# Per-token sums of expert outputs: rows loaded rank by rank during the last scatters

### What is the reference?

```python
top_e = lax.top_k(jnp.where(expert_mask, biased, -jnp.inf), TOP_K)[1]
gates = jnp.take_along_axis(scores, top_e, axis=1)
gates = gates / jnp.sum(gates, axis=-1, keepdims=True) * ROUTED_SCALE
...
routed = jnp.zeros((n_tok, dm), jnp.float32).at[row_tok].add(
    yb.reshape(n_rows, dm).astype(jnp.float32) * row_gate[:, None])
shared = swiglu(h, sh_gate, sh_up, sh_down).astype(jnp.float32)
return (routed + shared).astype(h.dtype)
...
x = x + m_lat[5] * rms_norm(y[:bn * n_lat].reshape(bn, n_lat, dm), norm_g[i, 3])
```

### What was edited?

GpSimd counts a new semaphore `final` in the last four experts: it begins at 5, rises by one as the scatter of each of the experts 60 to 63 is issued, and by one as each of the two chains of scatters has landed. Since expert n is copied to its buffer only after the scatter of n - 2 has landed, the issue of expert 60 + k stands for the landing of expert 58 + k, and `final >= 6 * passes + k` for all rows of rank k.

In `merge`, only the three loads of the first tile use this: pair n (ranks 2n and 2n + 1) waits for rank 2n + 1. In `combine` the loads are by rank (512 KB each, 12 of them): the gate row and the loads wait until the second product of expert 61 is done, since the rows now go into the weight slots 0 and 1; then rank k of both tiles is loaded once its count is there. The sums go rank by rank over the two tiles, and both tiles are finished after all sums.

```diff
--- before.py
+++ after.py
@@ -1712,6 +1712,7 @@
     hf_done, y_done, gu_done, x_turned, y_out, pass_done = r.hf_done, r.y_done, r.gu_done, r.x_turned, r.y_out, r.pass_done
     h_turned, h_out = r.h_turned, r.h_out
     scattered = [q(f"{L}e_scattered{i}") for i in range(2)]
+    r.final = q(f"{L}e_final")
 
     pool_steps = q(f"{L}e_pool_steps")
 
@@ -1918,6 +1919,7 @@
                 y_copy(GI - 1, s)
 
     def gpsimd(pool):
+        pool.sem_inc(r.final, TOPK - 1)
         pool.wait_ge(r.cleared, 1)
         npass = pool.value_load(r.passes[0:1, 0:1], min_val=1, max_val=4)
         with pool.Fori(0, npass) as b:
@@ -1972,15 +1974,25 @@
                     gather(i + (s + AHEAD) // UNROLL, (s + AHEAD) % UNROLL)
             for n in range(NE - 2 * UNROLL, NE):
                 scatter(n // UNROLL, n % UNROLL)
+                if n >= NE - 4:
+
+                    pool.sem_inc(r.final, 1)
                 if n + AHEAD < NE:
                     gather((n + AHEAD) // UNROLL, (n + AHEAD) % UNROLL)
 
             for i in range(2):
                 pool.wait_ge(scattered[i], (b * (NE // 2) + NE // 2) * 16)
+                pool.sem_inc(r.final, 1)
             pool.sem_inc(pass_done, 1)
         pool.sem_inc(r.all_scattered, 1)
 
     return Programs(sync, tensor, vector, scalar, gpsimd)
+
+
+def wait_rows(eng, r, npass, k):
+
+
+    eng.wait_ge(r.final, npass * TOPK + k)
 
 
 def merge(ctx, nc, m, io, r):
@@ -2014,8 +2026,9 @@
             attention_load(sp, m, io, c)
         for s in range(2):
             sp.dma_start(mrow[16 * s:16 * s + 16, :], m.MOD[1, s, 0:2, :].rearrange("i (k p) -> (i k) p", p=P)).then_inc(mod_in, 16)
-        sp.wait_ge(r.all_scattered, 1)
         for n in range(PAIRS):
+            if n < NP:
+                wait_rows(sp, r, npass, 2 * n + 1)
             if n == NP:
                 for s in range(2):
                     sp.dma_start(G[:, s, :], m.MOD[0, s, 5, :].partition_broadcast(P)).then_inc(gate_in, 16)
@@ -2136,28 +2149,28 @@
         return ctx.enter_context(nc.sbuf_tensor(f"{L}c_{name}", shape, dt))
 
 
-    SLOTS = 3
-    rows = [m.W[:, i, :].rearrange("p (k d) -> p k d", k=TOPK) for i in (0, 1, 3)]
+    rows = [m.W[:, t, :].rearrange("p (k d) -> p k d", k=TOPK) for t in range(nt)]
     G = sb("G", [P, 2, D])
     junk = sb("junk", [P, D])
     ssq, std, rstd = (sb(n, [P, nt]) for n in ("ssq", "std", "rstd"))
     q = m.sem
     gate_in = q(f"{L}c_gate_in")
-    rows_in = [[q(f"{L}c_rows_in{i}_{k}") for k in range(TOPK // 2)] for i in range(SLOTS)]
+    rows_in = [[q(f"{L}c_rows_in{t}_{k}") for k in range(TOPK)] for t in range(nt)]
     added, summed, squared, std_done, rec_done, scaled, x_done, stored = (
         q(f"{L}c_{n}") for n in ("added", "summed", "squared", "std_done", "rec_done", "scaled", "x_done", "stored"))
     shared = r.shared
     streams = 2 if nt > 2 else 1
 
     def sync(sp):
+        npass = sp.value_load(r.passes[0:1, 0:1], min_val=1, max_val=4)
+
+        sp.wait_ge(r.y_done, npass * NE)
         for s in range(streams):
             sp.dma_start(G[:, s, :], m.MOD[r.layer, s, 5, :].partition_broadcast(P)).then_inc(gate_in, 16)
-        sp.wait_ge(r.all_scattered, 1)
-        for t in range(nt):
-            if t >= SLOTS:
-                sp.wait_ge(summed, t - SLOTS + 1)
-            for k in range(0, TOPK, 2):
-                sp.dma_start(rows[t % SLOTS][:, k:k + 2, :], m.Y6.rearrange("(k t) d -> t k d", k=TOPK)[t * P:(t + 1) * P, k:k + 2]).then_inc(rows_in[t % SLOTS][k // 2], 16)
+        for k in range(TOPK):
+            wait_rows(sp, r, npass, k)
+            for t in range(nt):
+                sp.dma_start(rows[t][:, k, :], m.Y6.rearrange("(k t) d -> t k d", k=TOPK)[t * P:(t + 1) * P, k]).then_inc(rows_in[t][k], 16)
         for t in range(nt):
             sp.wait_ge(x_done, t + 1)
             sp.dma_start(io["out"][0, t * P:(t + 1) * P, :], m.X[:, t, :]).then_inc(stored, 16)
@@ -2173,23 +2186,17 @@
             dve.wait_ge(scaled, t + 1)
             dve.tensor_tensor(m.X[:, t, :], m.X[:, t, :], acc, ALU.add).then_inc(x_done, 1)
 
-        n = 0
+        for k in range(TOPK):
+            for t in range(nt):
+                acc = shared[:, t * D:(t + 1) * D]
+                dve.wait_ge(rows_in[t][k], 16)
+                if k:
+                    dve.wait_ge(added, (k - 1) * nt + t + 1)
+                last = dve.scalar_tensor_tensor(acc, rows[t][:, k, :], r.gk[:, t, k:k + 1], acc, ALU.mult, ALU.add)
+                last.then_inc(added if k < TOPK - 1 else summed, 1)
+        dve.wait_ge(gate_in, 16 * streams)
         for t in range(nt):
-            acc = shared[:, t * D:(t + 1) * D]
-            for k in range(TOPK):
-                dve.wait_ge(rows_in[t % SLOTS][k // 2], 16 * (t // SLOTS + 1))
-                last = dve.scalar_tensor_tensor(acc, rows[t % SLOTS][:, k, :], r.gk[:, t, k:k + 1], acc, ALU.mult, ALU.add)
-                if k < TOPK - 1:
-                    last.then_inc(added, 1)
-                    n += 1
-                    dve.wait_ge(added, n)
-                else:
-                    last.then_inc(summed, 1)
-            if t == 0:
-                dve.wait_ge(gate_in, 16 * streams)
-            else:
-                finish(t - 1)
-        finish(nt - 1)
+            finish(t)
 
     def scalar(act):
         for t in range(nt):
```

### What did one profiled run look like?

How to read it: one execution, slowest core, us unless ns; L and a number is a source line. 1 busy time by engine, 2 the same in 40 slices (tenths; PEclk the granted TensorE clock), 3 DMA queues, 4 the chain that set the end, 5 groups by cost and what they waited for, 6 DMA issues and landing times. The chain is left out here.

```text
span 1894.4 us, 27647 instructions
## 1 busy us (share of the span) xinstructions
PE 1478.6 (78%) x7171; PEld 723.5 (38%) x7172; DVE 906.1 (48%) x1947; ACT 436.7 (23%) x890; POOL 356.5 (19%) x595
## 2 busy tenths in 40 slices
PE   5998888597998777787829998864877877878781
PEld 2334336243443333333304565542433333434330
DVE  1796254464654344544436126444544444444444
ACT  3022232121112122212214105421222222222221
POOL 0020024122222222222100000003322222222210
PEclk9999998798999888998968999987989889898895
DMA  9847745399999999999878200055999999999974
GB/s 345 320 156 302 262 152 212 121 372 382 385 375 379 390 384 368 376 347 387 311 288 299 89 0 23 1 227 208 391 398 404 403 392 377 370 401 393 379 285 161
DMA packets 124518, 559.50 MB, mean 295 GB/s; under 512 B 20592, under 2 KB 21920, under 8 KB 85038
## 3 DMA queue, kind: packets, MB, share of 16 engines
q1 hardware_dynamic: 102838, 515.40, 71.1%
q0 software_dynamic: 19200, 37.90, 6.1%
q10 hardware_dynamic: 2424, 5.53, 0.7%
HBM read 543.44 MB, written 32.10 MB: 304 GB/s over the span
## 5 line engine op out<-in xcount | busy, mean ns | idle before, releaser
L1760 PE MATMUL ps<-W,moe_xT 128*64 128x256 f32 x1984 | 277.7, 428 | 129.0 <-issue 90.6
L1760 PE MATMUL ps<-W,att_qT 128*64 128x256 f32 x1632 | 231.0, 433 | 100.2 <-issue 70.1
L1840 DVE STREAM_TRANSPOSE att_qT<-att_v 32x256 f32<-32x256 f32 x616 | 268.1, 435 | 63.1 <-issue 47.6
L1840 DVE STREAM_TRANSPOSE moe_xT<-moe_xg 32x256 f32<-32x256 f32 x528 | 229.7, 435 | 65.6 <-issue 52.1
L1760 PEld LDWEIGHTS ps<-W,moe_xT 128*64 128x64 f32 x1984 | 150.2, 152 | 258.6 <-issue 214.7
L1760 PEld LDWEIGHTS ps<-W,att_qT 128*64 128x64 f32 x1632 | 124.7, 154 | 207.6 <-issue 172.8
L1858 DVE TENSOR_TENSOR att_tmp<-att_tmp,ps 128x256 f32<-128x256 f32 x64 | 27.0, 422 | 240.3 <-ACT att_tmp L1880 240.1
L1858 DVE TENSOR_TENSOR moe_hf<-moe_sl,ps 128x256 f32<-128x256 f32 x64 | 27.0, 421 | 227.3 <-ACT moe_sl L1880 227.2
L1808 PE MATMUL ps<-W,moe_hfT 128*64 128x512 f32 x496 | 119.0, 601 | 3.0 <-issue 3.0
L1763 PE MATMUL ps<-W,att_qT 128*128 128x512 f32 x208 | 101.5, 634 | 23.9 <-issue 18.7
L1808 PE MATMUL ps<-W,att_pdT 128*64 128x512 f32 x408 | 97.1, 596 | 0.4 <-issue 0.3
(11 more groups left out here) (347 smaller groups left out, 1665.4 us busy)
## 6 DMA issues: line engine op xcount, KB each, us to landing
W<-in_moe_w_gate SPq DMA_DIRECT2D x128, 1024.0 KB, 13.2
W<-in_moe_w_up SPq DMA_DIRECT2D x128, 1024.0 KB, 25.6
W<-in_moe_w_down SPq DMA_DIRECT2D x128, 1024.0 KB, 21.1
W<-in_ada_w SPq DMA_DIRECT2D x48, 1024.0 KB, 6.5
W<-y_scratch SPq DMA_DIRECT2D x18, 1024.0 KB, 13.8
W<-in_da_w_qkv SPq DMA_DIRECT2D x6, 2048.0 KB, 10.3
W<-in_cf_w_in SPq DMA_DIRECT2D x3, 2048.0 KB, 24.2
W<-in_cf_w_out SPq DMA_DIRECT2D x1, 4096.0 KB, 13.6
```

Of the source, the lines that this page charges most:

```text
L1760: mm = pe.matmul(up_bank(s)[j * SMALL:(j + 1) * SMALL, :, 0:P], xT[:, s % 2, k, 0:SMALL], up_weights(s, k)[:, :, j * P:(j + 1) * P], start ...
L1840: last = dve.transpose(xT[p * BLK:(p + 1) * BLK, s % 2, :, t * BLK:(t + 1) * BLK], xg[t * BLK:(t + 1) * BLK, s, :].rearrange("t (k p) -> t ...
```

### What were the times without the change?

| | before |
|---|---|
| median of 3 runs | 1898.93 us (1898.47 to 1899.53) |
| profiled execution: its own time, its span | 1896.24 us, 1894.4 us |
| TensorE busy | 1478.6 us (78% of the span) |
| VectorE busy | 906.1 us (48%) |
| ScalarE, GpSimd busy | 436.7 us (23%), 356.5 us (19%) |
| mean DMA rate over the span | 295 GB/s |
| layer 0: last scatter issued, first and last sum of `merge` started | 967.2, 976.1 and 1023.3 us |
| layer 1: last scatter issued, first and last sum of `combine` started | 1860.9, 1869.6 and 1884.7 us |

### What was predicted before the run?

The prediction took both places to be bound by scatter, load and VectorE sum after the last expert. Savings of 9 us in layer 1 and 4 in layer 0 made 13, giving 1886.0 us, range 1882.0 to 1891.0.

### Did it help?

The kernel now needs 0.79% less time.

With the change the kernel takes 1883.35 us (median of 4 runs, 1881.65 to 1885.08), a ratio of 0.9921 to the kernel before (95% interval 0.9907 to 0.9935): 15 us less, between 12.3 and 17.7. Beside the experiments it was timed a second time, with 0.9931 (0.9915 to 0.9948), 13 us less. The profiled execution took 1884.13 us, with a span of 1882.4 us.

A forecast was written before the change was run, and what follows sets the result against it.

The forecast's parts named there:

- What bounds the end: In both layers, the way from the last expert's rows to their sum: scatter, load, VectorE; the experts are not sped.
- Layer 1's size: At the kernel's end, early loads and sums of ranks 0 to 2: end near 1885.3 us instead of 1894.4, about 9 saved.
- The forecast's own terms: After tile 0's last sum: square, table load and root 2.9 us, two finishes of 2.8 each, store 3.0.
- Layer 0's size: Tile 0's loads: pair 0 ahead (2.8 us), pair 1 about 2.5 us earlier; later pairs 3 to 5 sooner, taken as 4.
- The feared way to a slower kernel: Reads beside the last scatter delay rank 5 some 20 us instead of 3, both layers: about 1915 us; chance of slower 0.03.
- The sum: Whole kernel: 9 us from its end plus 4 us from layer 0 make 13 us saved.

### Why the total held while layer 0's share did not

**The main cause.** At the end of the kernel, half of the rows (ranks 0 to 2 of each token's six experts, 3 MB of 6) are loaded, and for the most part added, while the experts 62 and 63 are still at work. Ranks 3 and 4 (2 MB) are loaded while the last scatter is on its way, and only rank 5 (1 MB) behind its landing; before, all 6 MB were. From the issue of the last scatter to the end (the tail) it took 33.5 us before, and 22.6 and 22.9 us with the change. Three kernels take this apart. With the loads and sums by rank but nothing started early, the tail was 33.1 us: the order is worth half a microsecond. With ranks 0 to 2 early and ranks 3 to 5 held until every row had landed, it was 24.6 us: starting half of the rows early is worth 8.5 us. With ranks 3 and 4 going beside the last scatter as well, it was 22.6 to 23.7 us in four traces: another 0.9 to 2.0 us. The first two of these kernels have one trace each.

**What bounds the end (predicted: scatter, load, sum, in a row): right.** With the last layer put back to the old loads behind every scatter, the time came back too, to a ratio of 0.9994 (0.9980 to 1.0007). Nothing of the experts' own work had to become faster for the gain.

**Layer 1's size (predicted 9 us, measured about 10.5): a step too small.** The mean of four tails with the change is 23.1 us, and of the two with the old loads 33.6. The prediction let ranks 3 and 4 be issued 1.1 us behind the issue of the last scatter. In the trace the first of them goes out 0.03 us before GpSimd's record of that scatter begins, and all four are issued by 1.7 us after it. Tile 0's last sum ended 11.2 us after the scatter's issue instead of the forecast 12.6 (1871.05 against 1859.84 us), and 11.6 to 12.4 us after it in the three other traces with this end. Square, table load, root, the two finishes and the store took 11.3 to 11.4 us. The forecast's own terms for them (2.9, twice 2.8, and 3.0 us) make 11.5, though it put the end 11.8 us behind the sum.

**Layer 0's size (predicted 4 us, measured 1.8): this step failed.** The tail here, from the issue of the layer's last scatter to the second tile's first sum, was 19.2 and 19.5 us in the two traces without the change in layer 0, and 17.4 to 17.7 us in four with it. The forecast took 4 us, from 2.8 us for pair 0 (ranks 0 and 1) and an issue about 2.5 us earlier for pair 1 (ranks 2 and 3), as if the last scatter would land as before, after some 3.5 us. But the read of pair 1 (1 MB) was issued ahead of that scatter and ran beside it, and the scatter landed after about 7 us. Behind it waited not one rank but pair 2 (ranks 4 and 5), the gate rows and the nine loads of the other tiles, all in the sync engine's order. The DMA engines moved only half of what they do with loads queued, so nothing covered the delay. The stretches of the changed kernel from the scatter's issue show it; the columns are the stretch, its us, busy us (and instructions) of TensorE's matmuls, its weight loads, VectorE, ScalarE and GpSimd, TensorE's granted clock (0.50, its lower level of 1.2 GHz, with TensorE idle), the DMA engines' busy share, and GB/s:

```profile
969.00:976.40 7.40, 0.00 (x0) 0.00 (x0) 1.50 (x2) 0.00 (x0) 1.01 (x1) 0.50 0.68 199
976.40:980.00 3.60, 0.00 (x0) 0.00 (x0) 1.07 (x1) 0.00 (x0) 0.00 (x0) 0.50 0.79 241
...
980.00:990.00 10.00, 0.00 (x0) 0.00 (x0) 5.74 (x6) 2.73 (x4) 0.00 (x0) 0.50 1.03 397
```

During the scatter the transfers moved 199 GB/s, and 241 in the 3.6 us after it, against 397 once the loads were queued. With the reads beside the last scatters of both layers held until these had landed, the scatter here landed after 3.3 us and the tail was 16.7 us; with pair 1 alone held back it was 3.3 us again and 17.1 us, and the time was that of the change (1885.0 against 1884.8 us). So pair 0 alone gave 2.1 to 2.8 us, as forecast, and pair 1, forecast at about 2.5 us, gave nothing: by the tails it took 0.3 to 1.0 us of that away, little more than the 0.4 us by which the two kernels with the same layer 0 differ. What the early read of pair 1 gains it takes from the scatter.

**The feared way to a slower kernel (reads hold the last scatter's writes back): it did happen, in small.** In layer 1 the scatter took 3.08 us to land in all four kernels with no reads beside it, and 6.1 to 7.3 us in all four with ranks 3 and 4 beside it; the forecast gave 20 us for this case, and about 1915 us for the kernel, where 17 us more in both layers on 1886 make 1920. Part of the spread among these four is VectorE's doing: GpSimd's own instruction took 0.92 us where the scatter landed after 6.14 us, as it did without reads, and 1.09, 1.47 and 1.63 us, with sums beside it, where that took 6.48, 6.97 and 7.28 us. At the end of the kernel this did less harm than the early reads gained (a tail of 22.6 to 23.7 us against 24.6 without them), as the DMA worked on rows that were needed anyhow, and only rank 5, 1 MB, was left: its first half was in 3.7 us after the landing. The page DMA: Bandwidth & Descriptors of the Trainium skill (section on queues, rings and completion order) says that each DMA engine takes turns, packet by packet, between the queues that have work for it. A scatter that takes twice as long with a queue of loads beside it agrees with this.

**The sum.** By the tails the change is worth about 10.5 + 1.8 = 12.3 us, against the forecast of 9 + 4 = 13; the two misses nearly cancel. That the total came out was luck, and it is no proof of the parts. The timed difference was 15 us (12.3 to 17.7) at first and 13 us (9.9 to 16.1) the second time. What lies beyond 12.3 us is within the spread of single runs, whose expert stages differ by some us.

**What stays open.** The kernel with the reads beside both last scatters held back took 1889.6 us, though its tails are within 1 us, taken together, of the change's. In its trace the expert stages between the tails were 4 to 5 us longer than in those of the change, with the same instructions, and TensorE was busy there for 695.9 us against 691.9 and 686.5. From the issue of expert 60's scatter to that of the last, it took 24.1 us at a mean granted clock of 0.83, and the change 23.5 us at 0.90 and 20.2 us at 0.99. So the longer time goes with a lower clock ahead of the tail. What lowered the clock was not settled: the kernel before had 0.82 in that stretch (23.9 us), and the one with pair 1 alone held back 0.98 (19.9 us). Ranks 3 and 4 were never held back alone, so whether holding them has a part in it is not shown either.

### What carries over to other kernels?

A wait for "all rows have landed" in front of a long reload can be split when the index tells which rows can still be written: loading and adding the finished half during the last producers was worth 8.5 of the last 33 us here, while reordering alone was worth half a microsecond. Reads that were issued beside the last write lengthened it here, from 3.1 to between 6.1 and 7.3 us, so let only as much depend on it as the early reads leave over, and keep loads that everything else queues behind away from it. Judge such a change by its tail, from the last producer's issue to the consumer, when single runs spread by as much as the part in question.

### What did the hardware show that was not expected?

The signal that GpSimd gives behind a scatter in its program came ahead of GpSimd's record of that scatter. The loads that waited for it were issued at 1859.81 us in layer 1 and 968.84 us in layer 0, while GpSimd's records of the scatters, which are rough, begin at 1859.84 and 969.01 us. The lead was 0.03 us in all four traces with such loads in layer 1, and 0.17 or 0.18 us in all four with them in layer 0. An increment behind such an instruction in the program should thus not be taken to say that the transfer has begun; the rows that this change reads were all written two experts earlier.

VectorE's sums lengthen GpSimd's instructions. In the kernel with layer 0 alone put back to wait for every scatter, the copy of the scatter indices took 1.25 us beside a sum, and 0.18 us for the two scatters before and the one behind it:

```profile
1855.49 2.53 DVE L2195 SCALAR_TENSOR_TENSOR hT<-W,moe_gk,hT 128x1024 f32<-128x1024 f32 x2 [0.55 <-DMA W<-y_scratch]
1855.57 1.25 POOL L1962 COPY moe1e_isc<-moe1e_table 128x1 int32<-128x1 int32 x1 [5.18 <-ACT moe_y L1896]
...
1860.83 0.18 POOL L1962 COPY moe1e_isc<-moe1e_table 128x1 int32<-128x1 int32 x1 [1.61 <-ACT moe_y L1896]
```

It began 0.08 us after the first sum and ended at 1856.82 us, as that sum ended (near 1856.77 us, at 1.28 us for a sum). The instruction that issues the scatter was longer too beside sums, up to 1.83 us instead of 0.9, in the kernel in which layer 0 reads only pair 0 early. The early sums thus have a small price ahead of the tail: in the change's own trace the copy before the last scatter took 0.56 us instead of 0.18, and it stands in the chain that ended last. The page SBUF — State Buffer of the Trainium skill (section on the two separate sides) says that VectorE and GpSimd share one pair of ports, which a VectorE operation with two inputs in SBUF, if it starts first, holds for its whole length against a GpSimd operation that reads SBUF. The copy that waited for the end of a sum agrees with it.
